# A retention layer on eight cores: the output step on ScalarE in three parts, k's transposes ahead of it, sample states two at a time

### What does this kernel compute?

```python
def step(R, inp):
    qc, kc, vc = inp
    s = jnp.einsum('bhid,bhjd->bhij', qc, kc) * dmask[None]
    o = jnp.einsum('bhij,bhjv->bhiv', s, vc) + \
        jnp.einsum('bhid,bhdv->bhiv', qc, R) * xi[None, :, :, None]
    R = R * g_c[None, :, None, None] + \
        jnp.einsum('bhjd,bhjv->bhdv', kc * zeta[None, :, :, None], vc)
    return R, o
...
mu = jnp.mean(o, axis=-1, keepdims=True)
var = jnp.mean(jnp.square(o - mu), axis=-1, keepdims=True)
o = ((o - mu) * lax.rsqrt(var + EPS)).reshape(B, L, D_V) * gn_gain.astype(jnp.float32)
```

### What does the change do?

The list of steps is made anew. "o" on ScalarE was square root, copy of R, normalisation in one step. It becomes three: "o" (the copy of R), "sd" (the square root, with the scales on VectorE) and "nm" (the normalisation), the latter two after "vb" and "sc" of the next tile. "tr" of the tile comes ahead of "o" of the tile before it. On VectorE the update of R comes ahead of the statistics. "Q" and "U" are split into halves "Qa" and "Q" in the list, with up to two casts between them; six of these groups stood inside the tile loop, now eight do, at tiles 1 to 8. The output's transposes follow the group of the same tile, and all use bank 3. Sample states are updated in pairs, one pair in each of the tiles 1 to 8, with matmuls on the 32 rows that hold four sequences, in banks 2 and 4; the mask of k is made once for four casts, with rows 8 by 8 of every 32, so that there are 4 masks for each pair of heads and not 16.

```diff
@@ -100,52 +100,60 @@
 def hp_steps():
 
     steps = []
-    cast, seq = [0], [0]
-
-    def sample(k):
+    cast = [0]
+
+    def casts(k):
         for _ in range(k):
-            if cast[0] in (5, 9, 13) or cast[0] == 16 and ("qR", 3) not in steps:
-                steps.append(("qR", (cast[0] - 1) // 4 - (cast[0] < 16)))
-            if cast[0] < 16:
-                steps.append(("cast", cast[0]))
-                cast[0] += 1
-            if seq[0] < 16 and cast[0] > min(seq[0] + 2, 15):
-                steps.append(("seq", seq[0]))
-                seq[0] += 1
-                if seq[0] == 16:
-                    steps.append(("so", 0))
+            steps.append(("cast", cast[0]))
+            cast[0] += 1
+            if cast[0] % 4 == 0:
+                steps.append(("mask", cast[0] // 4 - 1))
+
+    def group(kind, n, inside):
+        steps.append((kind + "a", n))
+        casts(inside)
+        steps.append((kind, n))
 
     for f in (0, 2, 1, 3):
-        steps.append(("Q", (f, 2)))
-    steps += [("va", 0), ("vb", 0), ("tr", 0), ("R", 0), ("sc", 0)]
-    for i, (f, u) in enumerate([(0, (0, 0)), (2, (1, 0)), (1, (0, 1)), (3, (1, 1))]):
-        steps.append(("Q", (f, 0)))
-        if i == 0:
-            steps.append(("sv", 0))
-        else:
-            sample(1)
-        steps.append(("U", u))
-        sample(1)
-    between = {1: ("Q", (0, 1)), 2: ("Q", (2, 1)), 3: ("Q", (1, 1)), 4: ("Q", (3, 1)), 5: ("U", (0, 2)), 6: ("U", (1, 2))}
+        group("Q", (f, 2), 0)
+    steps.extend([("va", 0), ("vb", 0), ("tr", 0), ("R", 0), ("sc", 0)])
+    group("Q", (0, 0), 0)
+    steps.append(("sv", 0))
+    group("U", (0, 0), 1)
+    group("Q", (2, 0), 1)
+    group("Q", (1, 0), 0)
+    group("U", (1, 0), 1)
+    group("Q", (3, 0), 1)
+    between = {1: ("Q", (0, 1)), 2: ("Q", (2, 1)), 3: ("Q", (1, 1)), 4: ("Q", (3, 1)), 5: ("U", (0, 1)), 6: ("U", (0, 2)),
+               7: ("U", (1, 1)), 8: ("U", (1, 2))}
     for n in range(1, 10):
         steps.append(("va", n))
+        steps.append(("tr", n))
         if n >= 2:
             steps.append(("o", n - 1))
-        steps.append(("tr", n))
-        if n >= 3:
-            steps.append(("ot", n - 2))
-        sample(1)
+        if n <= 8:
+            steps.append(("seq", n - 1))
+        if n in (2, 4, 6, 7):
+            steps.append(("qR", {2: 0, 4: 1, 6: 2, 7: 3}[n]))
+            if n == 7:
+                steps.append(("so", 0))
         steps.append(("vb", n))
         steps.append(("sc", n))
+        if n >= 2:
+            steps.append(("sd", n - 1))
+            steps.append(("nm", n - 1))
         if n in between:
-            steps.append(between[n])
-            sample(1)
-        if n >= 7:
-            steps += [("z", (0, 2 * (n - 7) + k)) for k in range(2) if n < 9 or k == 0]
+            group(*between[n], 2 if n <= 6 else 0)
+            if n >= 2:
+                steps.append(("ot", n - 1))
+        if n == 8:
+            steps.extend([("sd", 0), ("nm", 0), ("z", (0, 0))])
         if n == 9:
-            steps.append(("ot", 0))
-    assert seq[0] == 16
-    tail = {1: [("o", 9)], 2: [("ot", 8)] + [("z", (1, k)) for k in range(5)], 4: [("ot", 9)]}
+            steps.append(("z", (0, 1)))
+    assert cast[0] == 16
+    tail = {1: [("ot", 0), ("o", 9), ("z", (0, 2))], 2: [("sd", 9), ("nm", 9), ("ot", 8), ("z", (0, 3)), ("z", (0, 4))],
+            3: [("z", (1, 0))], 4: [("ot", 9), ("z", (1, 1))], 5: [("z", (1, 2))], 6: [("z", (1, 3))],
+            7: [("z", (1, 4))]}
     k = 0
     for fc in range(4):
         for wh in range(3):
@@ -165,7 +173,7 @@
 GROUP_BANK = {}
 for _step, _n in HP_STEPS:
     if _step in ("Q", "U"):
-        GROUP_BANK[_step, _n] = 2 * (len(GROUP_BANK) % 2) if len(GROUP_BANK) < 12 else 0
+        GROUP_BANK[_step, _n] = 2 * (len(GROUP_BANK) % 2) if len(GROUP_BANK) < 10 else 0
...
-def ot_bank(n):
-    return 4 if n == 0 else 3 if n >= 8 else 2
-
-
 def v_bank(n):
-    return 0 if n == 8 else 1
+    return 1
...
@@ -357,7 +361,7 @@
         ratio = tab[:, 528:592].rearrange("p (w t) -> p w t", w=4)
         identb = V("identb", 256, BF16)
         stat = V("stat", 480)
-        gns = [V("gns", 128, boff=128 * i) for i in range(2)]
+        gns = [V("gns", 80, boff=80 * i) for i in range(3)]
         WK = [V(("QK", "Vw")[b], 16384, BF16, "p (k n) -> p k n", k=16) for b in range(2)]
         QK = V("QK", 16384, BF16, "p (k n) -> p k n", k=16)
         Vw = V("Vw", 16384, BF16, "p (k n) -> p k n", k=16)
@@ -503,18 +507,20 @@
             for hp in range(4):
                 for step, n in HP_STEPS:
                     ti = LOOP[n] if isinstance(n, int) and n < 10 else None
-                    if step == "Q":
+                    if step in ("Qa", "Q"):
                         f, c = n
-                        bank = GROUP_BANK[step, n]
+                        bank = GROUP_BANK["Q", n]
                         c0, c1 = (QCOL if f < 2 else KCOL)[c]
-                        w.wait_ge(v_hT, x_no((3, 6, 8)[c]))
-                        claim(2 * bank, 2 * bank + 1)
-                        for kc in range(16):
+                        if step == "Qa":
+                            w.wait_ge(v_hT, x_no((3, 6, 8)[c]))
+                            claim(2 * bank, 2 * bank + 1)
+                        for kc in range(8) if step == "Qa" else range(8, 16):
                             w.wait_ge(d_qk[kc // 8], hp)
                             ins = e.matmul(ps[:, bank * 512:bank * 512 + c1 - c0], lhsT=QK[:, kc, f * 128:(f + 1) * 128],
                                            rhs=hT[:, kc, c0:c1], start=(kc == 0), stop=(kc == 15))
-                        ins.then_inc(p_q.h, p_q.up((hp, f, c)))
-                        release((2 * bank, 2 * bank + 1), (v_rot, (hp, f, c)))
+                        if step == "Q":
+                            ins.then_inc(p_q.h, p_q.up((hp, f, c)))
+                            release((2 * bank, 2 * bank + 1), (v_rot, (hp, f, c)))
                     elif step in ("va", "vb"):
                         bank = v_bank(n)
                         if step == "va":
...
                         c0, c1 = UCOL[c]
-                        w.wait_ge(v_hT, x_no((3, 6, 8)[c]))
-                        claim(2 * bank, 2 * bank + 1)
-                        for kc in range(16):
+                        if step == "Ua":
+                            w.wait_ge(v_hT, x_no((3, 6, 8)[c]))
+                            claim(2 * bank, 2 * bank + 1)
+                        for kc in range(8) if step == "Ua" else range(8, 16):
...
@@ -590,7 +598,7 @@
                         rbf_key = ("R", hp, n)
                     elif step == "ot":
                         w.wait_ge(a_gn, (hp, n))
-                        ob = ot_bank(n)
+                        ob = 3
                         claim(2 * ob, 2 * ob + 1)
                         src = onS if n == 0 else on[n % 2]
                         pv = PH(2 * ob).bitcast(BF16)
@@ -619,14 +627,17 @@
                                                skip_group_check=True, tile_position=(0, 32 * g))
                         ins.then_inc(p_att.h, p_att.up(("qR", hp, n)))
                     elif step == "seq":
-                        s = n
-                        w.wait_ge(v_st, ("km", hp, s))
-                        claim(8, 9)
+                        w.wait_ge(v_st, ("km", hp, n // 2))
+                        claim(4, 5, 8, 9)
                         for h in range(2):
-                            ins = e.matmul(PH(8 + h), lhsT=kppm[s % 2][:, h, :], rhs=vS[:, h * 256:(h + 1) * 256],
-                                           start=True, stop=True)
-                        ins.then_inc(p_att.h, p_att.up(("skv", hp, s)))
-                        release((8, 9), (v_st, ("Rs", hp, s)))
+                            for k in (2 * n, 2 * n + 1):
+                                r = 32 * (k % 4)
+                                ins = e.matmul(PH(4 * (1 + k % 2) + h), lhsT=kppm[(n // 2) % 2][r:r + 32, h, :],
+                                               rhs=vS[r:r + 32, h * 256:(h + 1) * 256], start=True, stop=True,
+                                               tile_position=(r, 0))
+                        ins.then_inc(p_att.h, p_att.up(("skv", hp, n)))
+                        release((4, 5), (v_st, ("Rs", hp, 2 * n)))
+                        release((8, 9), (v_st, ("Rs", hp, 2 * n + 1)))
                     elif step == "so":
                         release((14, 15), (a_gn, (hp, 0)))
                     elif step == "g":
...
@@ -847,7 +858,7 @@
                     elif step == "tr":
                         w.wait_ge(p_att, ("tr", hp, n))
                         if n == 0 and hp > 0:
-                            w.wait_ge(v_st, ("km", hp - 1, 15))
+                            w.wait_ge(v_st, ("km", hp - 1, 3))
                         dst = kS if n == 0 else kpp[n % 2]
                         pv = PH(6).bitcast(BF16).rearrange("p (h n) -> p h n", h=4)
```

(66 more changed lines are left out.)

### Where does the old version spend its time?

One profiled execution on the slowest core, in us unless ns is written; L12 is line 12 of the kernel. 1 busy time (PEld: TensorE's weight loads), 2 busy tenths in 40 slices (PEclk: granted clock), 3 DMA queues, 4 the chain that ended last, 5 costly groups with the idle time before them and its releaser, 6 DMA issues.

```text
span 2261.5 us, 32878 instructions; the slowest of 8 cores (2249.2 to 2261.5 us)
## 1 busy us (share of the span) xinstructions
PE 2118.0 (94%) x12304; PEld 1166.5 (52%) x12304; DVE 990.1 (44%) x1777; ACT 777.2 (34%) x1599; POOL 104.6 (5%) x200
## 2 busy tenths in 40 slices
PE   5998799879997899779999999999999999999998
PEld 3454456445554565446444666666666665444443
DVE  4665443554355425553354654544555544000023
ACT  2742421333123311431233555555555554000010
POOL 1000000000000000000000000000000001001000
PEclk9999999999999999999999999999999999999999
DMA  9963464245423543264675543443433434956188
GB/s 154 228 155 99 92 103 82 89 95 96 90 75 90 110 68 93 76 124 80 154 214 170 100 75 57 75 72 60 75 63 69 75 58 79 196 96 117 52 250 271
DMA packets 99552, 247.42 MB, mean 109 GB/s; under 512 B 27306, under 2 KB 61610, under 8 KB 85810
## 3 DMA queue, kind: packets, MB, share of 16 engines
q0 software_dynamic: 28736, 133.18, 34.8%
q1 hardware_dynamic: 68068, 102.70, 14.2%
q10 hardware_dynamic: 2592, 9.44, 1.2%
HBM read 327.83 MB, written 46.35 MB: 165 GB/s over the span
## 4 chain that ended last, share of the span: by engine, by line
PE 84%; DVE 6%; ACT 3%; issue 3%; DMA 2%; DVEq 0%; POOL 0%; ACTq 0%; SPq 0%; POOLq 0%
PE ps L715 30%; PE ps L731 15%; PE ps L641 15%; PE ps L514 6%; PE ps L694 6%; PE ps L525 4%; PE ps L494 2%; PE ps L469 2%; PE ps L538 2%; DMA arena<-xall 1%; DVE arena L1077 1%; ACT arena L814 1%; DVE arena L1190 1%; ACT arena L854 1%; DVE arena L1206 1%
## 5 line engine op out<-in xcount | busy, mean ns | idle before, releaser
L715 PE MATMUL ps<-arena 128*128 128x384 bf16 (+1 forms) x4224 | 687.9, 326 | 1.3 <-DMA arena<-arena 1.3
L715 PEld LDWEIGHTS ps<-arena 128*128 128x128 bf16 x4224 | 413.2, 98 | 275.9 <-issue 1.7
L641 PE MATMUL ps<-arena 128*128 128x384 bf16 (+1 forms) x2304 | 383.4, 328 | 6.3 <-DVE arena L1217 6.3
L731 PE MATMUL ps<-arena 128*128 128x512 bf16 x1584 | 342.2, 379 | 0.4 <-DVE arena L1339 0.4
L641 PEld LDWEIGHTS ps<-arena 128*128 128x128 bf16 x2304 | 225.7, 98 | 156.7 <-issue 10.5
L731 PEld LDWEIGHTS ps<-arena 128*128 128x128 bf16 x1584 | 154.9, 98 | 187.4 <-issue 0.8
L1294 DVE SCALAR_TENSOR_TENSOR arena<-arena 128x1184 f32<-128x1184 f32 x88 | 127.7, 1451 | 267.3 <-ACT arena L963 257.8
L890 ACT ACTIVATE arena<-ps 128x386 f32<-128x386 f32 x144 | 70.6, 494 | 290.0 <-PE ps L641 251.5
L525 PE MATMUL ps<-arena 128*128 128x512 bf16 x640 | 157.5, 392 | 0.1
L514 PE MATMUL ps<-arena 128*128 128x384 bf16 (+2 forms) x768 | 148.9, 352 | 2.4 <-DVE arena L1157 2.0
L1297 DVE SCALAR_TENSOR_TENSOR arena<-arena 128x1184 f32<-128x1184 f32 x88 | 127.7, 1451 | 9.2
(11 more groups left out here) (145 smaller groups left out, 1958.5 us busy)
## 6 DMA issues: line engine op xcount, KB each, us to landing
arena<-wup POOLq DMA_DIRECT2D x44, 1024.0 KB, 8.2
arena<-wg POOLq DMA_DIRECT2D x48, 512.0 KB, 5.7
arena<-wdn POOLq DMA_DIRECT2D x44, 512.0 KB, 7.6
arena<-xall SPq DMA_DIRECT2D x17, 1024.0 KB, 6.4
arena<-sr SPq DMA_DIRECT2D x64, 256.0 KB, 3.5
nr_s<-arena SPq DMA_DIRECT2D x64, 256.0 KB, 2.2
x1d<-arena SPq DMA_DIRECT2D x9, 1024.0 KB, 5.1
arena<-x1d SPq DMA_DIRECT2D x9, 1024.0 KB, 10.1
```

The lines of the kernel that those rows point to most:

```text
L641: ins = e.matmul(ps[:, bank * 512:bank * 512 + c1 - c0], lhsT=G[i % 6][:, kc, :], rhs=hT[:, kc, 126 + c0:126 + c1], start=(kc == 0), stop= ...
L715: ins = e.matmul(ps[:, bank * 512:bank * 512 + c1 - c0], lhsT=wb[:, kc, hf * 128:(hf + 1) * 128], rhs=h2T[:, kc, c0:c1], start=(kc == 0), ...
L731: ins = e.matmul(PSf(bank), lhsT=actT[:, kc, 128 * t:128 * t + 128], rhs=DS[down_slot(pc)][:, kc % 4, :], start=(kc == 0), stop=(kc == NJ ...
```

### How fast was the old version?

| | |
|---|---|
| median of 3 runs | 2263.47 us (2260.23 to 2263.67) |
| the profiled execution, its own time | 2263.03 us |
| its span, slowest core (the eight: 2249.2 to 2261.5) | 2261.5 us |
| granted TensorE clock, mean by core | 0.984 to 0.990 |
| TensorE busy (matmuls) | 2118.0 us, 94% |
| VectorE busy | 990.1 us, 44% |
| ScalarE busy | 777.2 us, 34% |
| chain that ended last, by engine | PE 84%, DVE 6%, ACT 3%, issue 3%, DMA 2% |

### What was expected?

TensorE was taken to bound the kernel: 92 us of waits gone less 62 us of new ones gives 30 us, plus 10 us for the clock, so 2263 - 40 = 2223 us, with 2178 to 2252 us for 8 times in 10.

### Faster or slower?

The kernel now needs 1.7% less time.

The changed kernel took 2224.05 us (median of 4 runs, 2221.32 to 2227.84), the kernel before 2262.99 us on the same chips. The ratio is 0.9831, with a 95% interval of 0.9811 to 0.9852: 39 us faster, 1.7%.

The account below looks back on a forecast made before the run.

Parts of the forecast that it names:

- a chance of 0.03: For the kernel's time: chances 0.90 faster, 0.03 the same, 0.07 slower.
- Both kinds of wait: TensorE in the tile loop: scores waiting for k's transposes' copy, 78.1 us, and sample updates for VectorE, 13.6 us, both go.
- The second cast of tiles 2 to 6: It needs a state loaded after a same-tile store, delaying k's transposes: 11 us loop against under 9 us matmuls, 42 us.
- The output's transposes follow their normalisation too closely: New wait of TensorE for the normalisation, an estimated 0.5 us in 32 tiles, or 16 us.
- The query products and the first tile's rotary: Gathering query products and the first tile's rotary may cost 4 us.
- 10 us for the clock: TensorE's clock can be low after a wait; fewer or shorter waits were counted as 10 us gained.
- The three new waits: State loop 42 us, output's transposes 16 us, query products with first tile's rotary 4 us: 62 us.
- The strongest way to slower: Same state loop: store and load 4.5 us longer under weights' traffic, 20 tiles lose 90 us more, about 2313 us.

### Why was the prediction right?

The forecast was 2223 us, from 2178 to 2252, and 2224.05 us was measured. The gain of 1.7% is clear of the noise. But if "faster" is to mean by 2% or more, this is the outcome that was given a chance of 0.03, and the forecast of 2223 us lay there too: on that reading the 0.90 for "faster" did not fit its own sum. The main cause of the outcome is a trade: TensorE no longer waited 78.1 us for ScalarE's copy of k's transposes, which had been queued behind the output step, and it waited 47.2 us in a new place, for a half-bank that ScalarE freed only after casting a state that was still on its way.

- "Both kinds of wait, about 92 us, go." Those two rows did go: 78.1 us (scores behind the copy of k's transposes) and 13.6 us (sample updates). That the first was caused by the queue is shown from the kernel before: with k's transposes ahead of the output step alone it took 2187 us, 76 us less, and with the output step divided alone 2209.2 us, 53 us less. The pairs of states were not tried alone, but these two kernels, without the pairs, still waited 10.4 and 13.5 us for the sample updates.
- "The second cast of tiles 2 to 6 makes a loop of about 11 us, some 2.1 us in 20 tiles, or 42 us." Measured: 47.2 us in 20 waits, 2.36 us each. The store took 2.7 us at the median and not 2.2 as in the kernel before. With both casts moved behind the output's transposes the wait left the list and the kernel took 2167.8 us; with a sixth state buffer, and no step moved, 8.5 us of it were left and it took 2177.6 us.
- "The output's transposes follow their normalisation too closely, 0.5 us in 32 tiles, or 16 us." The product was near, its factors were not: 20.6 us in 20 waits of 1.0 us. No run took this wait away by itself, so that its price is not shown.
- "The query products and the first tile's rotary cost 4 us." This term was mis-sized. The rotary alone cost 9.5 us, where the kernel before had 2.0 us of such waits. 6.1 us of it fell on k's transposes in the first tile, as only the first half of v's projection now stands between the last rotary and them; 2.5 and 0.9 us fell on projections that waited for a bank. The query products waited for nothing.
- "10 us for the clock." TensorE was busy for 15.5 us less with the same count of 12304 matmuls. Most of it is the clock: the 512 matmuls of 384 columns for q and k alone went from 97.8 to 87.1 us (352 to 326 ns each), while those of v's projection went from 157.5 to 161.8 us, behind the new waits. Some 3 us are not, by an estimate from the timelines: four products of sample states on 32 rows each occupy TensorE for 0.32 us, where four of before, in two steps of two, took 0.43 us, and there are 32 such sets.
- The sum: waits went from 134.0 to 107.6 us, 26.4 us less, where 30 were forecast; with 15.5 us of busy time that is 41.9 us, and the spans differ by 42.0 us. The three new waits were 15 us dearer than forecast together (77.3 us against 62); 5.5 us more from busy time, and small waits of before that had not been counted and were gone too (3.1 us of the output's transposes, 6.3 us ahead of the gates), made most of that up. So the mechanism was foreseen, but that the total came within 1 us is luck: errors of 15 us cancelled.
- The strongest way to slower, store and load 4.5 us longer under the weights' traffic, did not come: they took 2.7 and 3.6 us at the median.

What the forecast did not ask is whether the trade was needed. One line of the list, k's transposes ahead of the output step, gave 76 us alone, and the whole change 39. Nor does the order help in every kernel: in the changed kernel, putting k's transposes back behind the output step gained 28 us (2196.1 us). The waits for the half-bank fell from 47.2 to 27.0 us; by the timelines, because they now stood behind the output's matmuls, so that VectorE's update and then the store of the states started sooner (in one tile the store came 1.6 us after k's transposes, and 4.7 us in the changed kernel). Once the casts stood behind the output's transposes, the same step back gained nothing (2173.0 against 2167.8 us), which fits. What remains open is the split of the last 19 us, from 2187 us (order alone) to 2167.8 us (the whole change with its casts moved): pairs, masks, groups at other tiles and the divided step were not taken apart.

### What carries over to other kernels?

A queue that serves one engine in order passes on every wait in it: before placing an instruction that waits for a transfer, look at what stands behind it on the same engine and who needs that. Follow the buffer ring from the update through store and load to the next use, add up one round, and compare it with the period of the loop, above all when two updates come at once. When a change is made of several orders and sizes, time each alone: here one of them was worth nearly twice the whole.

### What did the runs show of the hardware?

After a wait of TensorE of 2.88 us the granted clock over the next 4.8 us was 0.64, and after one of 1.97 us it was 1.00 over the same steps. The length of the wait alone does not decide: behind two waits of 2.16 us each, the same 16 matmuls took 4.40 us once and 2.76 us once. Over a whole kernel the clock is worth real time. With the output step divided alone, the matmuls were those of the kernel before, the waits of TensorE fell by 32.9 us, and the span fell by 53.9 us, as TensorE was also busy for 20.8 us less at a mean clock of 0.996 in place of 0.984. So a wait taken away can be worth more than its length.
